# A decoder layer in one block: two weight slots of the second stage move into the dead key stacks

### Which function is being tuned?

```python
hn = rmsnorm(h, norm_mix_g); proj = hn @ w_in           # w_in: 1024 x 8192
qa, ka, va, qb, kb, vb, ga, gb = split(proj)            # 1024 columns each
oa = differential attention of qa, ka, va (8 heads, RoPE, softmax, two maps mixed with lambda)
ob = stick-breaking attention of qb, kb, vb (16 heads)
oa = rmsnorm(oa, subln_g) * (1 - lam_init)
merged = sigmoid(ga) * (oa @ w_out_a) + sigmoid(gb) * (ob @ w_out_b)
h = h + merged @ w_out
h = h + square(relu(rmsnorm(h, norm_mlp_g) @ w_up)) @ w_down     # 4096 wide
return rmsnorm(h, norm_final_g)[:, 16:]
```

### What was edited?

Both stages now stand in one block: the border with its barrier is gone, and the semaphores of both are cleared at the end. What the barrier had kept in order is kept by waits. New homes of data:

- row slots 0 and 1 are loaded into the `k_stack` tiles (`first_raw`, the same memory), slot 0 once the A scores of unit 7 are done, slot 1 once all are. Their high parts go over the cosine and sine tables and into a part of `hn_hi`; their low parts over the raw slot itself. Slot 0 is split inside unit 7, slot 1 during the gates.
- `ob`'s high and low rows are made during the gates, over the dead `att`.
- slots 2 to 7 are loaded where slots 0 to 7 were; 8 and 9 when the last gate product is done, into new places; the rows x come in unit 3; the first gain behind slot 9, the last gain at the end.
- PE's list gets one half of `ub` 1 ahead of the turns of `oa`; `LOW_SPLITS` puts several of DVE's splits behind its `empty` and `low` steps; the two roots (ACT) and reciprocals (DVE) become powers on POOL.

The diff, cut to its core and without the change of indentation:

```diff
+class RowSlots:
+    def __init__(self, s, first_low, first_raw, table_high, first_high, gates, raws, ob):
+        ...
+        self.high = [table_high[:, :, :].rearrange("p t c -> p (t c)")[:, 0:WIDE], first_high[:, :]]
+        self.low = stacks(first_low)
+        self.first_raw, self.raw = stacks(first_raw), [raws[:, i, :] for i in range(RAW2 - 2)]
+        self.ob = [ob[:, i, 0:D] for i in (0, 3)]
+        ...
@@ stage_attend, sync
+            if u == 3:
+                sp.wait_ge(scaled, len(norm_tiles))
+                sp.dma_start(x_rows[:, :], a["x_rows"]).then_inc(rows.x_loaded, 16)
...
         for n in range(FIRST_GATE + 3, N_SLOTS):
             load_w(n)
+            if n == FIRST_GATE + 3:
+                sp.wait_ge(scored, 3 * (len(HEADS) * (UNITS - 1) + 2))
+                load_row_slot(0)
+            elif n == FIRST_GATE + 4:
+                sp.wait_ge(scored, 3 * len(HEADS) * UNITS)
+                load_row_slot(1)
         sp.wait_ge(v_done, KEY_TILES * UNITS)
-        for n in range(RAW2):
-            sp.dma_start(wide_raw(n), a["w_rows"][n]).then_inc(wide_loaded[n], 16)
+        for n in range(2, RAW2):
+            load_row_slot(n)
@@ stage_attend, scalar: values_phase and the gates
             sigmoids(u, "B0")
+            if u == UNITS - 1:
+                rows_high(0)
             values_high(u, 6)
...
+            if n == 5:
+                ob_high(0)
             if n == 8:
                 shift_b(w, 0)
+            if n == 10:
+                rows_high(1)
             if n == LAST_VALUES:
                 out_part(w)
             if n == LAST_VALUES + 1:
                 shift_b(w, 1)
+                ob_high(1)
@@ stage_attend, vector: values_phase and the gates
             values_low(u, 7)
+            if u == UNITS - 1:
+                rows_low(0)
             turned_low(u, "A", 1)
...
+            if n == 6:
+                ob_low(0)
...
             if n == LAST_VALUES + 1:
                 sum_b(w, 1)
+                rows_low(1)
+                ob_low(1)
@@ new, on scalar and vector
+        def rows_high(n):
+            act.wait_ge(*rows.loaded(n))
+            ...
+            act.activation(rows.high[n], rows.place(n), ACT.Copy).then_inc(rows.hi_done, 1)
+        def rows_low(n):
+            dve.wait_ge(rows.hi_done, n + 1)
+            dve.tensor_tensor(rows.low[n], rows.place(n), rows.high[n], ALU.subtract).then_inc(rows.lo_done, 1)
@@ stage_finish
-    steps = halves("ub", 0) + turn_of("oa", 0) + turn_of("oa", 1) + halves("ub", 1) + halves("ua", 0)
+    steps = halves("ub", 0) + [("half", "ub", 1, 0)] + turn_of("oa", 0) + turn_of("oa", 1) + [("half", "ub", 1, 1)] + halves("ua", 0)
...
-    LOW_SPLITS = {("wo", 1, 0): (), ("wo", 0, 1): (wo + 1,), ("wo", 1, 1): (wo + 2,), ("up", 0, 0): (wo + 3, wo + 4)}
+    LOW_SPLITS = {("ub", 0, 1): (), ("oa", 1, 0): (5, 6), ("ua", 0, 0): (), ("ua", 0, 1): (8,), ("m", 0, 0): (9,), ("ua", 1, 1): (10,),
+                  ("m", 1, 0): (11, 12), ("wo", 1, 0): (), ("wo", 0, 1): (wo + 1,), ("wo", 1, 1): (wo + 2,), ("up", 0, 0): (wo + 3, wo + 4)}
@@ stage_finish, sync
+            if n >= RAW2 + 2:
                 sp.wait_ge(*split_done(n - RAW2))
...
+        sp.wait_ge(gate_done, GATE_PRODUCTS)
         for n in range(RAW2, N):
             load_w(n)
+            if n == RAW2 + 1:
+                sp.dma_start(gain[:, :], a["norm_mlp_g"].broadcast_to([P, D])).then_inc(gain_loaded, 16)
@@ stage_finish, tensor: before the first matmul of a product
+                elif first and product_no[x, g] == 3:
+                    pe.wait_ge(last_lo_done, len(TURN_NO))
+                elif first:
+                    pe.wait_ge(gate_copied, 2 + product_no[x, g])
@@ stage_finish, scalar: the end
-        row_norm(1)
-        row_root(1)
+        row_norm(1)
@@ stage_finish, gpsimd
+        pool.tensor_scalar(o_mean[:, :], o_ssum[:, :], 1.0 / P, EPS, ALU.mult, ALU.add).then_inc(o_meaned, 1)
+        pool.wait_ge(o_meaned, 1)
+        pool.tensor_tensor(o_rstd[:, :], o_mean[:, :], minus_half[:, :], ALU.pow).then_inc(o_inverted, 1)
+        pool.wait_ge(meaned, 2)
+        pool.tensor_tensor(rstd[:, 1:2], ssum[:, 1:2], minus_half[:, 0:1], ALU.pow).then_inc(rooted, 1)
```

More of the change, by code:

```diff
@@ L1218, in stage_finish @@
+def stage_finish(nc, block, s, ps, a, outs, o_ssum, o_gain, x_rows, minus_half, ident, rows, attended, out, stored):
+    gate_done, gate_copied, masked, o_squared, last_lo_done = attended
+    gates = rows.gates
     FC = D_FF // BANK
@@ new lines, in stage_finish @@
+    w_hi, w_lo = s.sb("f_hi", [P, RING2 - 2, WIDE], F32R), s.sb("f_lo", [P, RING2 - 2, WIDE], F32R)
+    more_raw = s.sb("f_raw", [P, 2, WIDE])
+    last_gain, gain = s.sb("f_last_gain", [P, D]), s.sb("f_gain", [P, D])
+    merged = s.sb("f_merged", [P, D])
+    high = rows.high + [w_hi[:, i, :] for i in range(2)]
+    low = rows.low + [w_lo[:, i, :] for i in range(2)]
+    rows.raw.extend(more_raw[:, i, :] for i in range(2))
+    o_mean, o_rstd = s.sb("f_o_mean", [P, UNITS]), s.sb("f_o_rstd", [P, UNITS])
@@ new lines, in stage_finish @@
+    y = merged
+    ssum, rstd = s.sb("f_ssum", [P, 2]), s.sb("f_rstd", [P, 2])
+    relu, r = s.sb("f_relu", [P, 2, BANK]), s.sb("f_r", [P, 2, BANK])
+    gated = r[:, 0, :]
+    wide = {x: [s.sb(f"f_{x}t{i}", [P, n * P], F32R) for i in range(2)] for x, n in (("oa", KT), ("r", KT))}
+    wide["ob"] = wide["m"] = rows.ob
+    wide["hm"] = wide["oa"]
+    w_hi_done, w_lo_done, w_used = rows.hi_done, rows.lo_done, s.sem("f_w_used")
+    gain_loaded, last_gain_loaded = s.sem("f_gain_loaded"), s.sem("f_last_gain_loaded")
@@ new lines, in stage_finish, with splits_behind @@
+    source = {"oa": outs[:, 0, :], "m": merged[:, :], "hm": y[:, :]}
+    slot_used, count = [], 0
+    def splits_behind(at):
+        if at + 1 < len(steps) and steps[at + 1][0] == "turn":
+            return []
+        first = at
+        while steps[first][0] == "turn":
+            first -= 1
+        if steps[first][0] == "front":
+            return []
+        return [slot_of[steps[first][1:]] + RING2]
+    for x, g, i in using:
+        last = x != "dn" and i == 1
+        count += not last
+        slot_used.append((done, product_no[x, g] + 1) if last else (w_used, count))
@@ new lines, in _, with load_w @@
+    @block.sync
+    def _(sp):
+        def load_w(n):
+            if n >= RAW2 + 2:
+                sp.wait_ge(*split_done(n - RAW2))
+            sp.dma_start(rows.place(n), a["w_rows"][n]).then_inc(rows.sem(n), 16)
+        sp.wait_ge(gate_done, GATE_PRODUCTS)
+        for n in range(RAW2, N):
+            load_w(n)
+            if n == RAW2 + 1:
+                sp.dma_start(gain[:, :], a["norm_mlp_g"].broadcast_to([P, D])).then_inc(gain_loaded, 16)
+        sp.dma_start(last_gain[:, :], a["norm_final_g"].broadcast_to([P, D])).then_inc(last_gain_loaded, 16)
+        for half in range(2):
+            c = slice(half * BANK, (half + 1) * BANK)
+            sp.wait_ge(normed, half + 3)
+            sp.dma_start(out[:, c], y[:, c]).then_inc(stored, 16)
+        sp.wait_ge(stored, 32)
@@ L1553, in build @@
+        ob = kept("ob", [P, 5, L], F32R)
         with ExitStack() as first:
             hn_hi, hn_lo = (first.enter_context(nc.sbuf_tensor(x, [P, KT, L], F32R)) for x in ("hn_hi", "hn_lo"))
[L1555 to L1562 removed]
```

2343 lines of the change are left out of this document (1161 added, 1182 removed).

### Where does the old version spend its time?

The page is one execution under the profiler, slowest core; times in us unless marked ns, Lnnn a source line. Parts: engine busy times, 40 slices in busy tenths (PEclk is TensorE's granted clock), DMA queues, the critical chain, the costliest instruction groups (busy, mean ns, idle before and its releaser), DMA issues. The chain is left out here.

```text
span 719.8 us, 11416 instructions; the slowest of 8 cores (708.7 to 719.8 us)
## 1 busy us (share of the span) xinstructions
PE 680.5 (95%) x4504; PEld 642.7 (89%) x4504; DVE 507.1 (70%) x705; ACT 393.8 (55%) x601; POOL 101.0 (14%) x106
## 2 busy tenths in 40 slices
PE   3999898999999999999999999999988789999996
PEld 2999887999999999999999999999976667888884
DVE  3874887775756766675676577658686978987783
ACT  5563563554554455455445554645475846766661
POOL 1212231033014004101400410140110000000000
PEclk9999999999999999999999999999999688888888
DMA  8632421003102301400230130022239999999930
GB/s 246 207 120 57 152 86 59 31 31 106 71 1 79 110 19 33 140 35 1 82 125 1 43 134 31 15 76 88 87 121 312 330 336 346 344 335 345 331 123 29
DMA packets 23845, 93.90 MB, mean 130 GB/s; under 512 B 4576, under 2 KB 7648, under 8 KB 18160
## 3 DMA queue, kind: packets, MB, share of 16 engines
q1 hardware_dynamic: 23792, 93.17, 39.3%
HBM read 88.37 MB, written 0.52 MB: 123 GB/s over the span
## 5 line engine op out<-in xcount | busy, mean ns | idle before, releaser
L459 PE MATMUL banks<-w_lo,hn_hi 128*128 128x256 f32 (+1 forms) x520 | 148.6, 286 | 0.5 <-DVE w_lo L867 0.5
L461 PE MATMUL banks<-w_hi,hn_hi 128*128 128x256 f32 (+1 forms) x520 | 147.6, 284 | 0.0
L460 PE MATMUL banks<-w_hi,hn_lo 128*128 128x256 f32 (+1 forms) x520 | 147.3, 283 | 0.0
L438 PE MATMUL banks<-hn_hi,w_lo 128*128 128x344 f32 (+1 forms) x384 | 125.0, 325 | 1.2 <-DVE w_lo L867 1.2
L439 PE MATMUL banks<-hn_lo,w_hi 128*128 128x344 f32 (+1 forms) x384 | 123.4, 321 | 0.0
L440 PE MATMUL banks<-hn_hi,w_hi 128*128 128x344 f32 (+1 forms) x384 | 123.0, 320 | 0.0
L1449 DVE TENSOR_TENSOR f_lo<-wide_slots,f_hi 128x2048 fp32r<-128x2048 f32 x44 | 100.3, 2290 | 23.5 <-ACT f_hi L1383 23.4
L459 PEld LDWEIGHTS banks<-w_lo,hn_hi 128*128 128x128 f32 (+1 forms) x520 | 98.0, 188 | 1.3 <-issue 0.9
L461 PEld LDWEIGHTS banks<-w_hi,hn_hi 128*128 128x128 f32 (+1 forms) x520 | 98.1, 189 | 0.5
L460 PEld LDWEIGHTS banks<-w_hi,hn_lo 128*128 128x128 f32 (+1 forms) x520 | 98.1, 189 | 0.4
L1383 ACT ACTIVATE f_hi<-wide_slots 128x2048 fp32r<-128x2048 f32 x44 | 84.0, 1911 | 25.4 <-PE banks L1363 18.8
(11 more groups left out here) (181 smaller groups left out, 1371.6 us busy)
## 6 DMA issues: line engine op xcount, KB each, us to landing
wide_slots<-in_w_rows SPq DMA_DIRECT2D x44, 1024.0 KB, 16.1
w_raw<-in_w_units SPq DMA_DIRECT2D x58, 512.0 KB, 4.9
rope<-rope SPq DMA_DIRECT2D x64, 43.0 KB, 1.9
att<-in_x SPq DMA_DIRECT2D x4, 512.0 KB, 12.5
rope<-in_w_units SPq DMA_DIRECT2D x3, 512.0 KB, 4.4
mask<-in_w_units SPq DMA_DIRECT2D x3, 512.0 KB, 5.1
rope<-rope SPq DMA_DIRECT2D x32, 44.0 KB, 1.9
outs<-in_x SPq DMA_DIRECT2D x2, 512.0 KB, 14.9
```

Source lines behind the costliest of these rows:

```text
L438: pe.matmul(out, lo(slot, k, P), x_hi, start=(k == 0), stop=False)
L459: pe.matmul(out, x_hi, lo(slot, k % 4, 2 * P), start=(k == 0), stop=False)
L460: pe.matmul(out, x_lo, hi(slot, k % 4, 2 * P), start=False, stop=False)
L461: mm = pe.matmul(out, x_hi, hi(slot, k % 4, 2 * P), start=False, stop=(k == KT - 1))
```

### What were the times without the change?

| | us |
|---|---|
| median of 2 runs | 722.55 (721.07 and 724.02) |
| profiled execution | 721.57 |
| its span on the slowest core (core 2) | 719.8 |
| spans of the other cores | 708.7 to 718.7 |
| PE busy | 680.5 (95%) |
| DVE, ACT, POOL busy | 507.1, 393.8, 101.0 |
| read from HBM by the core | 88.37 MB |

### What happened to the run time?

Run time went down by 1.6%.

The changed kernel takes **710.19 us** in the median of 13 runs (707.97 to 771.69), the kernel before in the same set 721.05 (10 runs). The ratio is **0.9844**, 95% interval [0.9822, 0.9867]; 1.5% less was forecast, and 711.9 us. The profiled execution took 709.64, its span is 707.9 on core 0, and the other cores have 701.0 to 706.6.

The account below looks back on a forecast made before the run. Bounds: DVE to m 0, slot landings to hm 1, then PE. Span 719.8 - 12.6 + 1.4 + 0.3 + 0.2 = 709.1, plus 1.8 around it and 1.0 to the median: 711.9 us, range 709.5 to 714.5 (8 in 10: 706.5 to 717.5).

Parts of the forecast that it names:

- The border: Between last gate matmul and first row slot: PE's 7.20 us of idle time gone, none over 1 us left.
- First half, 21.8 us: Last gate matmul to the turn of m 0: 21.8 us instead of 35.7, set by DVE; PE's own work 20 to 23.
- Second half, 43.4 us by landings: Last gate matmul to the turn of hm 1: 43.4 us by slot 11's landing, 41.5 by DVE alone, 56.0 before.
- Last unit +1.4: Unit 7: DVE's low part of slot 0 delays PE's next turn by 1.4 us, bounds 0 and 2.3.
- gates +0.3: Gates: ACT's added work on slot 1 and ob lets 0.3 us reach PE, bounds 0 and 1.9.
- The port question: Unit 7: DVE's low part of slot 0 might collide with POOL's product, 1.9 us more if they met; nothing added.
- The end, +0.2: Kernel's end: a power on POOL replaces a root and a reciprocal, 0.2 us more.
- The dense stretch, 101.4 us: Turn of hm 1 to PE's end: bound by PE, unchanged at 101.4 us.
- A: Up to hm 1: landings don't bind and the last unit absorbs its 1.4; 708.3 us, down to 705; chance 0.22.
- B: Dense stretch: the clock stays at 0.82 to the end; 714.5 us, up to 718; chance 0.15.
- C: Last unit and gates: slots 0 and 1, moved forward, are in the way, 3.34 us each; 718.6 us; chance 0.08.
- D: Row slots: PE short of food at each, clock falls to 1.2 GHz; 743.8 us with 13 slots; chance 0.05.

Follow-up runs that it names:

- early gain: Changed kernel with the first gain loaded during the gates into a dead att buffer instead of behind slot 9; ratio to the kernel before 0.9873.
- four slots not loaded: Changed kernel without the loads of slots 4 to 7, their splits reading the places of slots 2 and 3; ratio to the kernel before 0.9632.
- the two further edits: Changed kernel with slot 0 split earlier in the last unit (0.9859), or first gain loaded during the gates (0.9873); both together 0.9848 and 0.9692.
- late splits: Changed kernel with slots 0 and 1 still loaded early but split only at the head of the second stage; ratio to the kernel before 0.9834.
- the three kernels without a pause at the border: On the fourth chip: the changed kernel (0.9769), it with earlier slot 0 split and first gain (0.9692), it without loads of slots 4 to 7 (0.9632).

### Why was the prediction right or wrong?

- **The border** (7.20 us gone): right, no idle time between gates and row slots on any core.
- **First half, 21.8 us, DVE the bound, PE "no stronger bound":** the wrong engine. On the chip of the forecast PE was busy without a gap and took 22.7 on core 0, 22.5 to 22.7 on all cores; the working had PE at 20 to 23 and picked DVE. At the full clock it is 21.3, and there DVE is the bound (0.51 us of idle time ahead of the turn, on DVE's releaser). The term was 0.9 short.
- **Second half, 43.4 us by landings:** 44.4 on core 0, 42.95 in the mean. The number is near, the bound is only half right. At the full clock landings bind: the turn came at 43.0 there, and at 40.5 with the early gain and with the four slots not loaded. But on the chip of the forecast, at 0.82, the engines alone need 42.5, and not the 41.5 of the sum, as the sum took PE to be free; five of eight cores have that value, and the landings show on core 0 above all. That 43.4 lies between the two is in part luck. Two details failed as well: on core 0 ACT waits for DMA from slot 5 on, not only at slots 11 to 13; and the last wait ahead of hm 1 ran over slot 14, not 11: the high part of hm 0 stands in ACT's list behind slot 14, which landed at 594.29.
- **Last unit +1.4, gates +0.3:** PE's wait is 1.15, scan to gates' end 39.06 us against 37.47 in the mean of the cores, 1.6 in all for the forecast 1.7. Moving slot 0's split took 1.1 of it away. The port question (1.9 if they met) did not arise: DVE's low part of slot 0 began when POOL's product was done (core 0; DVE, then POOL):

```profile
520.84 2.28 DVE L1034 TENSOR_TENSOR k_stack<-first_raw,table_high 128x2048 fp32r<-128x2048 f32 x1
...
699.95 0.69 DVE L1602 TENSOR_TENSOR x_rows<-banks,x_rows 128x512 f32<-128x512 f32 x1 [2.10 <-PE banks L1454]
```

```profile
518.02 2.02 POOL L1260 TENSOR_TENSOR att<-att 128x1039 f32<-128x1039 f32 x1 [32.96 <-DVE att L1016]
...
556.89 1.98 POOL L1614 TENSOR_TENSOR f_o_rstd<-f_o_mean,minus_half 128x8 f32<-128x8 f32 x1
...
702.09 0.54 POOL L1616 TENSOR_TENSOR f_rstd<-f_ssum,minus_half 128x1 f32<-128x1 f32 x1 [143.22 <-DVE f_ssum L1571]
```

- **The end, +0.2:** from the start of the last sum to the power's end 2.68 us (699.95 to 702.63), against 2.49 to the reciprocal's end before (712.64 to 715.13): right. The power of eight columns took POOL 1.98 us and not the half microsecond of one column, with no cost, as DVE came for it later.
- **The dense stretch, 101.4 us, bound by PE:** 100.7 on the slowest core. The reason holds for that chip's clock alone, at which PE was never idle in this stretch on core 0. The step that failed is the reading of the earlier trace rows: PE's 80.70 of 80.70 and the DMA share of 0.97 beside it meant two bounds, and the text drew on the first only. At the full clock the stream binds from the last values on, the gain is about 7 us instead of 11, and it comes from two megabytes loaded earlier, not from the border. At the low clock it is the other way round: 8.2 us, of which 5 are the border.
- **Rivals.** A (more gain) is what the two further edits give, B happened on other chips' cores (103.8 us at 0.82 to the end), C and D did not show: the slots moved forward landed in time, and the lower level of 1.2 GHz was seen only behind the pause of the late splits, for some 4 us. No stretch of the changed kernel shown here has it.

### What carries over to other kernels?

Where PE and the DMA engines both stand at nine tenths or more, price an edit against each: how many bytes it takes out of the stream and how much idle time it takes from PE, and take the smaller gain on a chip whose clock you do not know. Idle time at a border is worth its length only if nothing behind it waits for landings; here PE could stand still for 5.2 us at the full clock and the kernel became 2.6 us shorter, while at the low clock it became 5.1 longer. A split put into a full unit can cost a good part of its duration (here 1.1 of 2.3 us) unless it stands where its engine waits anyway, here ahead of the scan. And read more than the slowest core: up to the turn of hm 1 the landings set the pace on core 0, and PE on five others.

### What did the hardware show beside it?

- The clock can be lowered for a pair of cores alone: in one execution core 0 and 1 had 0.956 and 0.954 while core 2 and 3, on the same die, had 0.993 and 0.992 (third chip, changed kernel). The Trainium skill (TensorE: Matmul & The Clock Gate, Seeing it yourself) has the whole die lowered to 13/16 of the clock as soon as three of its cores run dense matmuls. Neither this execution nor the second chip agrees: there eight cores ran them for nearly 100 us, and in all six runs of the changed kernel every core had 0.99 or more in the mean over the span. There the measurement decides.
- Which chip and which runs get the low clock stays open. In the runs that the ratios count, on the fourth chip 54 of 80 cores of the kernel before had it and 2 of 104 of the three kernels without a pause at the border; on the third chip such a tie did not show (26 of 160 against 18 of 72), on the second no core had it.
- One core draws 329 to 342 GB/s in the dense stretch with all eight loading, on all four chips; where landings bind it is 3.13 us from one slot to the next (second chip, core 0: 16 slots from 623.23 to 673.36 us).
